# Two-layer encoder trunk on eight cores: second weight sums moved from GpSimd to VectorE, with new orders in the opening and in the last FFN

**Profiler page.** The page is one execution under the profiler, slowest core; times in us unless marked ns, Lnnn a source line. Parts: engine busy times, 40 slices in busy tenths (PEclk is TensorE's granted clock), DMA queues, the critical chain, the costliest instruction groups (busy, mean ns, idle before and its releaser), DMA issues.

```text
span 561.5 us, 8115 instructions; the slowest of 8 cores (556.1 to 561.5 us)
## 1 busy us (share of the span) xinstructions
PE 551.1 (98%) x2754; PEld 463.4 (83%) x2754; DVE 388.5 (69%) x400; ACT 274.4 (49%) x325; POOL 83.1 (15%) x46
## 2 busy tenths in 40 slices
PE   6999999999999999999999999999999999999997
PEld 4988888888888888888888889988889878788886
DVE  1686656567525588965533767739789979988985
ACT  3453714534221436334313235447767669677772
POOL 3002051300051205300062031004002000000000
PEclk8799999999999999999999999999999999999999
DMA  8980330542600530463400411656455799999961
GB/s 193 265 272 1 101 124 1 164 137 76 223 2 0 186 114 2 134 206 98 162 1 0 117 35 49 201 189 243 136 180 195 234 312 327 309 307 328 345 217 39
DMA packets 41927, 87.43 MB, mean 156 GB/s; under 512 B 1696, under 2 KB 7072, under 8 KB 41888
## 3 DMA queue, kind: packets, MB, share of 16 engines
q1 hardware_dynamic: 41600, 86.64, 48.0%
q10 hardware_dynamic: 288, 0.27, 0.2%
HBM read 86.38 MB, written 0.52 MB: 155 GB/s over the span
## 4 chain that ended last, share of the span: by engine, by line
PE 83%; DVE 6%; ACT 5%; issue 4%; DMA 1%; DVEq 0%; ACTq 0%
PE bank L558 49%; PE bank L550 24%; PE bank L564 4%; PE bank L543 3%; PE bank L581 2%; ACT w_hi L956 2%; DMA x<-x 1%; DVE w_lo L1308 1%; PE bank L600 1%; ACT ht_hi L1061 1%; DVE kv_lo L1308 0%; DVE ht_lo L1312 0%; ACT junk L1112 0%; PE bank L815 0%; DVE x L1495 0%
## 5 line engine op out<-in xcount | busy, mean ns | idle before, releaser
L1308 DVE TENSOR_TENSOR w_lo<-raw,w_hi 128x2048 fp32r<-128x2048 f32 (+1 forms) x59 | 136.0, 2310 | 62.1 <-ACT w_hi L956 62.1
L956 ACT ACTIVATE w_hi<-raw 128x2048 fp32r<-128x2048 f32 (+1 forms) x60 | 108.9, 1820 | 75.6 <-PE bank L558 71.4
L550 PE MATMUL bank<-w_hi,op_hi 128*128 128x512 f32 (+1 forms) x344 | 88.1, 378 | 0.0
L558 PE MATMUL bank<-w_lo,op_hi 128*128 128x512 f32 (+1 forms) x344 | 86.2, 372 | 0.0
L558 PE MATMUL bank<-w_hi,op_lo 128*128 128x512 f32 (+1 forms) x344 | 86.1, 372 | 0.0
L558 PEld LDWEIGHTS bank<-w_hi,op_lo 128*128 128x128 f32 x344 | 61.8, 188 | 11.5
L558 PEld LDWEIGHTS bank<-w_lo,op_hi 128*128 128x128 f32 x344 | 61.8, 188 | 11.4
L550 PEld LDWEIGHTS bank<-w_hi,op_hi 128*128 128x128 f32 x344 | 60.4, 189 | 10.1
L550 PE MATMUL bank<-w_hi,act_hi 128*128 128x512 f32 x176 | 48.6, 394 | 0.0
L558 PE MATMUL bank<-w_hi,act_lo 128*128 128x512 f32 x176 | 47.8, 389 | 0.0
L558 PE MATMUL bank<-w_lo,act_hi 128*128 128x512 f32 x176 | 47.8, 389 | 0.0
(11 more groups left out here) (203 smaller groups left out, 819.3 us busy)
## 6 DMA issues: line engine op xcount, KB each, us to landing
raw<-w_gu SPq DMA_DIRECT2D x28, 1024.0 KB, 7.5
raw<-w_down SPq DMA_DIRECT2D x14, 1024.0 KB, 7.2
in_op<-w_gu SPq DMA_DIRECT2D x12, 1024.0 KB, 14.1
raw<-w_qkv SPq DMA_DIRECT2D x6, 1024.0 KB, 5.9
in_op<-w_down SPq DMA_DIRECT2D x6, 1024.0 KB, 19.2
raw<-w_o SPq DMA_DIRECT2D x4, 1024.0 KB, 5.4
x<-x SPq DMA_DIRECT2D x4, 512.0 KB, 9.7
raw<-w_gu SPq DMA_DIRECT2D x4, 512.0 KB, 3.8
```

Of the source, the lines that this page charges most:

```text
L550: pe.matmul(out, a[0], w[0], start=bool(start), stop=False, skip_group_check=True)
L558: ins = pe.matmul(out, a[i], w[j], start=False, stop=bool(last and stop), skip_group_check=True)
L956: nc.scalar.activation(split_tile(u)[0][:, 0:n], source(u)[:, 0:n], ACT.Copy).then_inc(hi_done, 1)
L1308: nc.vector.tensor_tensor(lo[:, 0:n], source(u)[:, 0:n], hi[:, 0:n].bitcast(F32), ALU.subtract).then_inc(lo_done, 1)
```

**Old kernel.**

| what | us |
|---|---|
| median of 3 runs (lowest, highest) | 562.28 (562.18, 562.85) |
| the profiled execution's own time | 563.05 |
| its span on the slowest core, 5 | 561.5 |
| spans of the 8 cores | 556.1 to 561.5 |
| TensorE busy | 551.1 (98%) |
| VectorE busy | 388.5 (69%) |
| ScalarE busy | 274.4 (49%) |
| GpSimd busy | 83.1 (15%) |
| TensorE's share of the chain that ended last | 83% of the span |

**Reference program.**

```python
def swiglu_ffn(h, w_gate_up, w_down):
    gu = jnp.einsum('btd,df->btf', h, w_gate_up)
    g, u = gu[..., :D_FF], gu[..., D_FF:]
    return jnp.einsum('btf,fd->btd', jax.nn.silu(g) * u, w_down)

def trunk(x, norm_mix, norm_ffn, pool_w, pool_b, pool_scale,
          attn_w_qkv, attn_q_gain, attn_k_gain, attn_w_o, ffn_w_gate_up, ffn_w_down):
    for i in range(DEPTH):
        h = rms_norm(x, norm_mix[i])
        j = i // N_MIXERS
        if i % N_MIXERS == 0:
            x = x + pool_mixer(h, pool_w[j], pool_b[j], pool_scale[j])
        else:
            x = x + attention_mixer(h, attn_w_qkv[j], attn_q_gain[j], attn_k_gain[j], attn_w_o[j])
        h = rms_norm(x, norm_ffn[i])
        x = x + swiglu_ffn(h, ffn_w_gate_up[i], ffn_w_down[i])
    return x
```

**Modification.** VectorE makes the second sum of each of the groups 1 to 5, directly behind the low part of that group's first weight (in group 1 behind the second top product). A semaphore of its own, `t2_done`, releases its readers, and GpSimd keeps the third and the last sum. In the opening the orders of ScalarE and VectorE are new: norms and operands are interleaved in another way with the first two weight splits, and the bias goes onto the third token block later. In the last FFN the transposition of a group's product and its split come after the second unit of the next group instead of the first.

```diff
--- before.py
+++ after.py
@@ -176,6 +176,11 @@
 def fg_count(g, b):
 
     return max(i for i, unit in enumerate(FG_UNITS) if unit[:2] == (g, b)) + 1
+
+
+def second_of(g):
+
+    return fg_count(g - 1, 1) + 1 if g else None
 
 
 def build(nc, x_in_d, gain_col, norm_mix1, norm_ffn, pool_w, pool_b, pool_scale, w_qkv, q_gain, k_gain, w_o,
@@ -294,7 +299,7 @@
         s12_done, s34_done = sem("s12_done"), sem("s34_done")
         op_turned, op_hi_done, op_lo_done = sem("op_turned"), sem("op_hi_done"), sem("op_lo_done")
 
-        t1_done, sums_done = sem("t1_done"), sem("sums_done")
+        t1_done, t2_done, sums_done = sem("t1_done"), sem("t2_done"), sem("sums_done")
         hi_done, lo_done, lo_pool_done = sem("hi_done"), sem("lo_done"), sem("lo_pool_done")
         gu_done, dn_done = sem("gu_done"), sem("dn_done")
         p0_copied, up_a_done, sum3_done, up_b_done = sem("p0_copied"), sem("up_a_done"), sem("sum3_done"), sem("up_b_done")
@@ -447,7 +452,7 @@
                     g, r = 2 * (m // 12) + m % 12 // 4, m % 4
                     is_split(sp, gu(g, (S2, S3, A12, S4)[r]))
                     if r in (0, 2):
-                        sp.wait_ge(sums_done, 3 * g)
+                        sp.wait_ge(sums_done, 2 * g)
 
             def load_group(g, r):
                 n, w = load_gu(g, r), GW[g]
@@ -905,7 +910,7 @@
                         (h2_lo_done, 1 if k0 == 0 else 2) if g == 0 else None, low_last=f == 0).then_inc(fg_done, 1)
                 if f == 0:
                     turn_h2(1)
-                elif (b, k0) == (0, 0):
+                elif f == second_of(g):
                     turn_act1(g - 1)
             for u in range(U_FD, N_UNIT):
                 c0 = 2 * (u - U_FD)
@@ -936,8 +941,10 @@
                     g, q = product(u)
                     if q == S1:
                         act.wait_ge(t1_done, g)
+                    elif q == S2:
+                        act.wait_ge(t2_done, g)
                     else:
-                        act.wait_ge(sums_done, 3 * (g - 1) + {S2: 1, S3: 2, A22: 3}[q])
+                        act.wait_ge(sums_done, 2 * (g - 1) + {S3: 1, A22: 2}[q])
                 elif u < U_FG:
                     landed(act, load_of(u))
                 else:
@@ -1005,16 +1012,16 @@
                 act.wait_ge(gu_done, 7 + j)
                 nc.scalar.activation(up_b[j][:, :], bank[:, 4 + j, :], ACT.Silu).then_inc(silu_b_done, 1)
 
+            first_norm(0)
             split_hi(0)
-            first_norm(0)
             first_norm(1)
             operand_hi(0)
+            operand_hi(1)
             first_norm(2)
             split_hi(1)
-            operand_hi(1)
             operand_hi(2)
+            operand_hi(3)
             first_norm(3)
-            operand_hi(3)
             operand_hi(4)
             operand_hi(5)
             gate_silu(0)
@@ -1283,7 +1290,7 @@
             for u in range(U_FG, N_UNIT):
                 if u < U_FD:
                     g, b, k0, n = FG_UNITS[u - U_FG]
-                    if (b, k0) == (0, 0) and g > 0:
+                    if u - U_FG == second_of(g):
                         turned1_hi(g - 1)
                     if u - U_FG + 1 == fg_count(g, 0):
                         act.wait_ge(fg_done, fg_count(g, 0))
@@ -1357,8 +1364,8 @@
             dve.wait_ge(bias_in, 16)
             nc.vector.tensor_tensor(bias_b[:, :], bias_b[:, :], scale_b[:, :], ALU.mult).then_inc(bias_scaled, 1)
             dve.wait_ge(bias_scaled, 1)
-            for t in range(NT - 1):
-                biased(t)
+            biased(0)
+            biased(1)
 
             def first_sum(g):
 
@@ -1369,6 +1376,14 @@
                 landed(dve, load_gu(g, 1))
                 nc.vector.tensor_tensor(wsum[:, 0:n], raw[1][:, 0:n], raw[0][:, 0:n], ALU.subtract).then_inc(t1_done, 1)
 
+            def second_sum(g):
+
+                n = 4 * GW[g]
+                landed(dve, load_gu(g, 3))
+                is_split(dve, gu(g, A11))
+                dve.wait_ge(t1_done, g)
+                nc.vector.tensor_tensor(raw[0][:, 0:n], raw[3][:, 0:n], wsum[:, 0:n], ALU.subtract).then_inc(t2_done, 1)
+
             def mixed(t):
 
                 dve.wait_ge(y_done, t + 1)
@@ -1409,21 +1424,22 @@
                 nc.vector.tensor_tensor(up_b[j][:, :], bank[:, 2 + j, :], up_b[j][:, :], ALU.mult).then_inc(bot_done, 1)
 
             mixed(0)
-            split_lo(0)
+            biased(2)
             dve.wait_ge(gain_in, 16)
             first_norm(0)
             mixed(1)
+            split_lo(0)
+            first_norm(1)
+            operand_lo(0)
             biased(3)
             mixed(2)
-            operand_lo(0)
-            first_norm(1)
             mixed(3)
             operand_lo(1)
             first_norm(2)
             operand_lo(2)
             split_lo(1)
+            operand_lo(3)
             first_norm(3)
-            operand_lo(3)
             token_sums(0)
             operand_lo(4)
             operand_lo(5)
@@ -1440,6 +1456,7 @@
             operand_lo(11)
             top_product(0)
             top_product(1)
+            second_sum(1)
             for n in range(12, 16):
                 operand_lo(n)
             split_lo(5)
@@ -1542,6 +1559,9 @@
                     if u + 3 < U_KV:
                         if u + 3 not in (*LO_POOL, dn(NPART - 1, 0)):
                             split_lo(u + 3)
+                        for g in (2 * p + 1, 2 * p + 2):
+                            if 1 < g < NG and u + 3 == gu(g, A11):
+                                second_sum(g)
                         if u == gu(2 * p, S3):
                             first_sum(2 * p + 1)
                         elif u + 3 == dn(p, 3) and p < NPART - 1:
@@ -1716,9 +1736,9 @@
             for u in range(U_FG, N_UNIT):
                 if u < U_FD:
                     g, b, k0, n = FG_UNITS[u - U_FG]
-                    if (b, k0) == (0, 0) and g > 0:
+                    if u - U_FG == second_of(g):
                         turned1_lo(g - 1)
-                    elif u - U_FG + 1 == fg_count(g, 1):
+                    if u - U_FG + 1 == fg_count(g, 1):
                         dve.wait_ge(fg_done, fg_count(g, 1))
                         dve.wait_ge(f_silu, g + 1)
                         if g >= 2:
@@ -1758,18 +1778,10 @@
                 nc.gpsimd.affine_select(out=win, in_=win, compare_op=ALU.not_equal, fill=1.0 / w - 1.0, base=-REACH,
                                         pattern=[[1, BAND]], channel_multiplier=-1).then_inc(inner_made, 1)
 
-            def second_sum(g):
+            def third_sum(g):
 
                 n = 4 * GW[g]
                 landed(pool, load_gu(g, 3))
-                is_split(pool, gu(g, A11))
-                pool.wait_ge(t1_done, g)
-                nc.gpsimd.tensor_tensor(out=raw[0][:, 0:n], in0=raw[3][:, 0:n], in1=wsum[:, 0:n], op=ALU.subtract
-                                        ).then_inc(sums_done, 1)
-
-            def third_sum(g):
-
-                n = 4 * GW[g]
                 pool.wait_ge(t1_done, g)
                 nc.gpsimd.tensor_tensor(out=raw[1][:, 0:n], in0=raw[3][:, 0:n], in1=raw[1][:, 0:n], op=ALU.subtract
                                         ).then_inc(sums_done, 1)
@@ -1779,7 +1791,7 @@
                 n = 4 * GW[g]
                 landed(pool, load_gu(g, 2))
                 is_split(pool, gu(g, S1))
-                pool.wait_ge(sums_done, 3 * g - 2)
+                pool.wait_ge(t2_done, g)
                 nc.gpsimd.tensor_tensor(out=wsum[:, 0:n], in0=raw[2][:, 0:n], in1=raw[0][:, 0:n], op=ALU.subtract
                                         ).then_inc(sums_done, 1)
 
@@ -1801,7 +1813,6 @@
                 nc.gpsimd.tensor_tensor(out=s_f[j][:, 3, :], in0=top[:, T:D], in1=s_f[j][:, 1, :], op=ALU.subtract
                                         ).then_inc(s34_done, 1)
             for g in range(1, NG):
-                second_sum(g)
                 third_sum(g)
                 last_sum(g)
```

**Outcome.** Change in run time: +0.68%.

The changed kernel takes 566.88 us (median of 4 runs, 565.98 to 567.72), against 562.31 us before (median of 4). The ratio of the times is put at 1.0068, with a 95% interval of 1.0055 to 1.0081; the two medians alone give 1.0081. The kernel is slower by about 4 us, clear of the noise and outside the forecast range. Its profiled execution took 565.98 us, with a span of 564.4 us on the slowest core, now core 0.

What follows compares the result with a forecast made beforehand. The prediction took TensorE to bound the kernel, busy for 551 of 561.5 us. Its terms, -0.8 - 0.3 + 0.4 + 0.7, came to about 0.0 us, so from 562.28 us it forecast 562.2 us, range 561.1 to 563.2 us.

Steps and rivals of the forecast that it cites:

- the first: Whole kernel: moving five GpSimd subtractions saves nothing by itself; only the opening, group 1 and the last FFN are touched.
- Group 1's wait: In group 1, the second sum delays two operand low parts past the transpose that reuses a bank: +0.7 us.
- The last FFN: In the last FFN, TensorE's 0.83 us wait for the first activation product goes: -0.8 us.
- The opening: In the opening, the second norm's wait goes, -0.3 us; the second weight's low part comes late, +0.4 us.

**Why the prediction was wrong.**

The forecast was 562.2 us, no change, from a saving in the last FFN, a small loss in the opening and a wait in group 1. The kernel took 566.88 us, against 562.31 us before.

**The main cause.** In the fourth of the six groups of hidden columns in layer 0's FFN (group 3, counted from 0), GpSimd's third weight sum holds VectorE. With the second sum gone from GpSimd, the third waits only for VectorE's first sum. It starts at 205.13 us and runs to 209.73 us; VectorE's low part of the group's first weight (what is left of the weight when its rounded high part is taken off), started at 206.09 us, ends 2.15 us after that and takes 5.79 us instead of 2.29. Then VectorE makes the second sum, 2.29 us. Behind that VectorE joins the group's two top products, which TensorE transposes. Together the hold and the second sum make them 6 us later against TensorE's work, while they had 4.4 us to spare (the first was ready at 210.94 us and transposed at 215.30 us). TensorE waits 1.81 and 0.83 us on all cores, and on half of them its granted clock falls to 1.2 GHz directly behind the wait, which cost the slowest core another 2.4 us. With one semaphore changed, so that the third sum starts only behind the second, the waits and the fall of the clock vanish and the kernel takes 1.0001 times the time before instead of 1.0068. With the third sum ahead of the second but both on GpSimd, so that the hold came without the added work, TensorE waited only 0.35 to 0.38 us.

**The step that failed** is the first: that moving the second sums saves nothing and touches only three places, the opening, group 1 and the last FFN. It allowed that TensorE could be made to stand still, but looked for that in the opening and in group 1 alone, and put groups 2 to 5 at nothing without a reason. Group 3 made TensorE wait 2.6 us on every core, and the lower clock behind it cost another 2.4 us on the slowest. A busy TensorE shows where there is no wait, not how much margin there is. The operation that left GpSimd had also delayed the next one: its wait for the first low part kept the third sum behind that low part. The kernel before showed the price of the collision: a low part at 226.74 us took 5.86 us under GpSimd's last sum (225.82 to 230.44 us), at a place with margin. Two questions were left out: what releases GpSimd's next sum once this one is gone, and how long before its reader each top product is ready.

**Group 1's wait** was right in place and cause, and too small where the hold met it. The forecast was that the second sum stands ahead of an operand's low part, whose bank the next transpose wants, for 0.7 us. The wait measured 0.6 us on the four cores where the second sum ran free. On the other four it was 1.25 to 1.83 us, 1.25 us on the slowest, since the third sum held the second there too (2.91 us instead of 2.29 on the slowest).

**The last FFN** was forecast to lose its wait of 0.83 us for the first activation product, and did: it is gone on every core, and no new one took its place. It was worth more than the 0.8 us. With the orders alone, the last FFN's matmuls end 1.4 us earlier against those before it: 1.0 us comes at the first product, because consecutive matmuls overlap and a listed pause of 0.83 us moves the next start by 0.99 us (477.35 to 478.57, at a usual step of 0.23), and most of the rest at two later products, each 0.16 us late before.

**The opening** was forecast to gain 0.3 us at the second norm and to lose 0.4 us at the second weight's low part (the two times behind that 0.4 differ by 0.3). The wait of 0.33 us for the second norm is gone on the slowest core. The wait for the low part appears at 0.8 us on four of the five cores that start the pooling products early (19.8 to 20.9 us), and stays under 0.15 us on the slowest. With only the new orders of opening and FFN the kernel takes 0.9968 times the time before, a gain of 1.8 us, where the terms for them add up to 0.7 us. Set side by side, the matmuls of the slowest cores of these two kernels differ by 2.6 us from the pooling products to the end: 0.5 us in the opening, 1.4 us in the last FFN, and 0.7 us at a token operand around 398 us. That last wait (0.53 us before) stands on four cores of eight before and on one with the orders alone, so it cannot be credited to them.

**The lower clock** was in no term. It fell on four of eight cores in the profiled execution, the slowest among them; its price in the median over executions was not measured by itself.

**What stays open.** The new orders with the sums moved, but the third sum behind the second, are still 0.33% slower than the orders alone. Group 1's 0.6 us and a wait of 0.5 us for a rotated key explain 1.1 us of the 1.9. The rest may be the token operand's wait, which is 1.22 us on the slowest core of that kernel; that is not shown. The key is late because VectorE pauses 0.46 us instead of 0.10 (core 5 of each) before the rotation's last addition, with the same operations around it; what makes it pause stays open.

**What to carry to other kernels.**

When an operation moves to another engine, look at what it leaves behind: the waits that it carried may have kept its neighbours apart, and the next operation in its old queue starts earlier. Before adding work to an engine that is not the bottleneck, measure its margin at each place where the bottleneck engine reads from it, by the end of the producer and the start of the reader. A stage without a single wait can be 4 us of delay away from one, as group 3 was.

**What the runs showed of the hardware.**

A VectorE subtraction of two SBUF operands that starts while a GpSimd subtraction of SBUF operands is under way does not run beside it. In all the traces, the 305 of 128x2048 that began inside a 4.6 us GpSimd subtraction, low parts and second sums alike, ended 2.14 to 2.16 us after it (2.5 to 5.9 us instead of 2.29). VectorE operations of 128x512 that read one operand from PSUM ran at their usual 0.67 to 0.69 us inside it, such as the top products' joins at 210.25 to 212.40 us before. The Trainium skill, page "SBUF — State Buffer", section "Who interferes with whom", states the rule: a VectorE instruction with two SBUF inputs contends with a GpSimd instruction that reads SBUF, the order of issue decides which of the two blocks, and an instruction with at most one SBUF input, outside the two-port modes, does not contend. The trace agrees: 5.79 us under the third sum, 2.29 us without it.

The clock fell behind pauses of 1.81 and 0.83 us in a stretch of otherwise unbroken matmuls, on four cores of eight in the changed kernel and on three of eight with the second sums alone moved, and not on the others with the same pauses. Behind single pauses of 2.68 and 3.04 us it fell on both cores that had them; behind single pauses of up to 1.83 us, once the pooling products had begun, it fell on none.
